# Scaling and turning the first token half between the sixth and the seventh product

### What does this kernel compute?

```python
# first block
x = x + conv_ffn(rms_norm(x, norm_ffn_g), ffn_w_up, ffn_conv_w, ffn_conv_b, ffn_w_down)
# second block begins with a norm of that x
xn = rms_norm_2(h, norm1_g)
proj = xn @ w_in
...
hn = rms_norm_2(h, norm2_g)
ff = jnp.square(jax.nn.relu(hn @ w_ff1))
h = h + ff @ w_ff2
hg = rms_norm_2(h, norm3_g)
ple_gate = jax.nn.sigmoid(hg @ w_ple_gate + b_ple_gate)
```

### Which lines change?

On TensorE, `norm_half(0)` of the norms n3 and n5 moves from behind the seventh product of the last chunk to in front of it (and the ring of PSUM banks is reordered accordingly). On VectorE, both halves-of-the-first-half scalings come ahead of the additions of P7, `lows(0)` and the low part of the next stage's first slab come between the additions of P7 and those of P4. On ScalarE, `evict(0)` comes right after the squares of the first two tiles, ahead of the high part of the next stage's first slab. In the second block's feed-forward part, in every chunk, the low part of B11 (`split(n + 1)`) is made before T1 (`sum1`) instead of after it.

```diff
 def down_parts(c):            # TensorE, first block; part_products(c) alike, with norm("n5", 4)
...
                 for m in range(m, len(PARTS)):
+                    if last and m == len(PARTS) - 1:
+                        norm("n3", 2)
                     products(m, part_slab(m), range(pairs))
...
-                ring[:] = list(range(NB))
+                ring[:] = [4, 5] + ring + [0, 1]
...
 def act_norm(n, gain, tag=None):            # ScalarE
...
                 for t in range(NT):
-                    if t == NT - 1:
+                    if t == NT - 1 and tag not in ("ffn1", "ffn2"):
                         evict(0)
                     added(t)
                     square(t, n)
                     if tag in ("ffn1", "ffn2") and t == 1:
+                        evict(0)
                         split(stage_slabs[stages.index(tag)] + 1)
...
 def dve_norm(n, gain, tag=None):            # VectorE
...
                     add_part = dve_ffn1() if tag == "ffn1" else dve_ffn2()
+                    made(0)
+                    made(1)
                     for m in (5, 6):
+                        if m == 6:
+                            lows(0)
+                            split(stage_slabs[stages.index(tag)] + 1)
                         for t in range(2):
                             add_part(len(F1.pairs) - 1 if tag == "ffn1" else CHUNKS - 1, m, t)
-                            if m == 5:
-                                made(t)
-                    split(stage_slabs[stages.index(tag)] + 1)
+                    made(2)
+                    made(3)
+                    split(stage_slabs[stages.index(tag)] + 2)
+                    lows(1)
+                    return
...
 def dve_ffn2():            # VectorE, second block
...
                         if j == 3:
                             sum2(c)
+                            split(n + 1)
                             sum1(c)
-                            split(n + 1)
                         first_tile(i)
```

More of the change, by code:

```diff
@@ L1279, in pe_ffn2 @@
                     part_products(c)
-                ring[:] = list(range(NB))
+                ring[:] = [4, 5] + ring + [0, 1]
             def part_products(c):
                 for m, (name, f, group, source, t0, cols) in enumerate(PARTS):
+                    if c == CHUNKS - 1 and name == "P4":
+                        norm("n5", 4)
                     n = len(slabs)
@@ L1342, in _ @@
                 "ssm": pe_ssm, "gates1": pe_gates1,
-                "wout1": lambda: (pe_wout("wo1", "w_out", 8, 8192), norm("n2", 1)), "ffn1": lambda: (pe_ffn1(), norm("n3", 2)),
+                "wout1": lambda: (pe_wout("wo1", "w_out", 8, 8192), norm("n2", 1)), "ffn1": lambda: pe_ffn1(),
                 "convin": pe_convin, "band": pe_band, "sgu": pe_sgu, "gla": pe_gla, "gates2": pe_gates2,
-                "wout2": lambda: (pe_wout("wo2", "w_out_2", 16, 0), norm("n4", 3)), "ffn2": lambda: (pe_ffn2(), norm("n5", 4)), "ple": pe_ple,
+                "wout2": lambda: (pe_wout("wo2", "w_out_2", 16, 0), norm("n4", 3)), "ffn2": lambda: pe_ffn2(), "ple": pe_ple,
             }
@@ L2484, in dve_norm @@
                 made(NT - 1)
-                split(stage_slabs[stages.index(tag)] + 2 if tag in ("ffn1", "ffn2") else slab_of[tag, 0, 1] + 2)
+                split(slab_of[tag, 0, 1] + 2)
                 lows(1)
```

### What does the profiler show before the change?

The page is one execution under the profiler, slowest core; times in us unless marked ns, Lnnn a source line. Parts: engine busy times, 40 slices in busy tenths (PEclk is TensorE's granted clock), DMA queues, the critical chain, the costliest instruction groups (busy, mean ns, idle before and its releaser), DMA issues.

```text
span 1990.7 us, 24000 instructions
## 1 busy us (share of the span) xinstructions
PE 1961.1 (99%) x9572; PEld 1617.1 (81%) x9572; DVE 1319.5 (66%) x1817; ACT 938.7 (47%) x1293; POOL 109.6 (6%) x120
## 2 busy tenths in 40 slices
PE   7999999999999999999999999999999999999998
PEld 7887788878888888888888687888888888888876
DVE  6857657577444787878878978743444476858676
ACT  5647543446332645454542635542323463544555
POOL 0004400221000000000010400000000000000000
PEclk9999999999999999999999999999999999999999
DMA  4320022222332342414143122223232335224032
GB/s 137 106 85 23 20 88 85 85 64 85 127 106 85 108 146 64 148 43 148 31 139 106 43 83 98 85 85 98 92 106 85 106 108 168 68 102 138 31 103 78
DMA packets 164509, 184.47 MB, mean 93 GB/s; under 512 B 6823, under 2 KB 125862, under 8 KB 164398
## 3 DMA queue, kind: packets, MB, share of 16 engines
q1 hardware_dynamic: 161070, 175.03, 27.7%
q10 hardware_dynamic: 2624, 5.78, 0.9%
q0 software_dynamic: 704, 2.13, 0.4%
HBM read 180.81 MB, written 2.12 MB: 92 GB/s over the span
## 4 chain that ended last, share of the span: by engine, by line
PE 93%; DVE 4%; ACT 2%; issue 1%; DMA 0%; POOL 0%; DVEq 0%; SPq 0%; ACTq 0%; POOLq 0%
PE ps L572 28%; PE ps L574 28%; PE ps L573 28%; PE ps L696 2%; PE ps L731 2%; PE ps L712 1%; PE ps L768 1%; DVE WL L2290 1%; PE ps L957 1%; ACT HH L1699 0%; DMA W<-in_w_in_dram 0%; DVE arena_r L3299 0%; DVE slots_r L2290 0%; DVE arena L3228 0%; ACT WH L1626 0%
## 5 line engine op out<-in xcount | busy, mean ns | idle before, releaser
L572 PE MATMUL ps<-HH,WH 128*128 128x512 f32 (+1 forms) x1464 | 559.8, 382 | 4.4 <-DVE HL L2437 4.1
L573 PE MATMUL ps<-HL,WH 128*128 128x512 f32 (+1 forms) x1464 | 556.8, 380 | 0.0
L574 PE MATMUL ps<-HH,WL 128*128 128x512 f32 (+1 forms) x1336 | 507.1, 380 | 0.0
L2290 DVE TENSOR_TENSOR WL<-W,WH 128x2048 fp32r<-128x2048 f32 (+2 forms) x142 | 321.5, 2265 | 274.6 <-ACT WH L1626 273.8
L1626 ACT ACTIVATE WH<-W 128x2048 fp32r<-128x2048 f32 (+2 forms) x143 | 268.5, 1879 | 147.6 <-PE ps L574 39.9
L572 PEld LDWEIGHTS ps<-HH,WH 128*128 128x128 f32 x1464 | 275.5, 188 | 58.6 <-DVE HL L2437 2.6
L573 PEld LDWEIGHTS ps<-HL,WH 128*128 128x128 f32 x1464 | 275.5, 188 | 51.5 <-issue 0.2
L574 PEld LDWEIGHTS ps<-HH,WL 128*128 128x128 f32 x1336 | 251.4, 188 | 47.4
L572 PE MATMUL ps<-WH,arena_r 128*128 128x512 f32 (+1 forms) x562 | 218.9, 390 | 2.6 <-DVE slots_r L2290 2.0
L574 PE MATMUL ps<-WH,arena_r 128*128 128x512 f32 (+1 forms) x562 | 218.3, 388 | 0.0
L572 PE MATMUL ps<-WH,HH 128*128 128x512 f32 x352 | 139.6, 397 | 1.6 <-DVE HL L2437 1.5
(11 more groups left out here) (410 smaller groups left out, 2740.1 us busy)
## 6 DMA issues: line engine op xcount, KB each, us to landing
W<-in_w_in_dram SPq DMA_DIRECT2D x50, 1024.0 KB, 5.2
W<-in_ffn_w_up_dram SPq DMA_DIRECT2D x44, 512.0 KB, 5.2
arena<-in_w_ff_dram SPq DMA_DIRECT2D x18, 1024.0 KB, 5.5
W<-in_w_gate_dram SPq DMA_DIRECT2D x16, 1024.0 KB, 5.1
W<-in_w_ff_dram SPq DMA_DIRECT2D x14, 1024.0 KB, 5.3
arena<-in_ffn_w_down_dram SPq DMA_DIRECT2D x12, 768.0 KB, 8.7
W<-in_w_out_dram SPq DMA_DIRECT2D x8, 1024.0 KB, 5.0
W<-in_w_branch_dram SPq DMA_DIRECT2D x8, 1024.0 KB, 5.0
```

What stands on the lines that cost most here:

```text
L572: pe.matmul(out_, st[0], mv[0], start=first, stop=False, skip_group_check=chained)
L573: pe.matmul(out_, st[0], mv[1], start=False, stop=False, skip_group_check=chained)
L574: return pe.matmul(out_, st[1], mv[0], start=False, stop=last, skip_group_check=chained)
L2290: dve.tensor_tensor(low[:, 0:n], raw[:, 0:n], plain(WH[:, j % RING, 0:n]), ALU.subtract).then_inc(slab_lo, 1)
```

### How long did it take before?

| what | value |
|---|---|
| time, median of 3 (1991.1 to 1992.21) | 1992.2 us |
| the profiled execution: time, span | 1992.47 us, 1990.7 us |
| granted TensorE clock, mean of the span | 0.998 |
| TensorE busy, share of the span | 1961.1 us, 99% |
| VectorE, ScalarE busy | 1319.5 us, 938.7 us |
| high part of a slab on ScalarE (L1626), mean of one | 1.88 us |
| low part of a slab on VectorE (L2290), mean of one | 2.27 us |
| addition of one product into X (L3007, L3332), median | 0.684 us, 0.683 us |
| waits of TensorE's matmuls (L572) for VectorE's low parts of the second block's feed-forward weights, 1640 to 1925 us | 1.5 us (L2290 into slots_r) and 0.6 us (L2290 into WL) |

### What did the forecast say?

TensorE, busy for 99% of the span, was taken as the bound, so only its gaps count. Terms 2.5 - 0.8 + 2.0 = 3.7 us more gave 1995.9 us, with a range of 1989.5 to 1998.5.

### Faster or slower?

The kernel needs nearly the same time, 0.24% more.

The changed kernel takes 1997.45 us (median of 8 runs) against 1992.3 us of the kernel before (8 runs): the ratio is 1.0024, with a 95% interval of 1.0015 to 1.0033. It is slower by 5.15 us. Of the runs of the experiments further down, two lie far outside (3319.09 and 8895.0 us, of 11 each) and are left out of the ratios.

The account below looks back on a forecast made before the run.

Parts of the forecast that it names:

- Norm behind the first block: After the first block's feed-forward part: transposes wait some 2 us, slab's high part behind eight roundings; next stage 2.5 us later.
- The first product's low part first: Second block's chunks: P1's 0.92 us wait goes, but P2 starts 0.6 us later; over three to four chunks 2 us lost.
- the chain that the forecast named: Second block's chunks: T1 2.2 us later blocks ScalarE's relu and B21's high part; forms and T4 about 1.9 us later.
- Norm behind the second block: Second block's end: longer P7 (5.4 us) has scaled tiles in time; slab ready at 1923.8 against 1924.7, 0.8 us gained.
- The strongest way to the other side: T1's delay fits the slack, first-product waits (2.1 us) are gained, first block's slab is not late: about 1988.5 us.

Follow-up runs that it names:

- another kernel with the same code in this part: Norms moved alone, plus the next stage's first slab made ahead of the first token half's roundings behind the first block; 1994.28 us, 1.0012 to the kernel before.

### Why was the prediction right, and where its terms were off?

**Main cause.** The changed kernel is 5.15 us slower (1997.45 against 1992.3 us) for two reasons of about the same size and a small one. First, VectorE makes the low part of B11 (the weights of the first product, P1) ahead of T1 (those of the second, P5): with this line moved alone, the second block's feed-forward part and norm took 2.56 us more, because VectorE then idles 1.38 us for ScalarE's high part of T1, and the low part of B21 reaches the third product, P2, late. Second, the norm behind the first block: with the norms moved alone, the first block's part took 2.13 us more, because the transposes wait 1.73 us for the scaled tile in front of the last product, P4, and the next stage 1.82 us behind P4 for the low part of its first slab (before: 0.34 and 1.16 us). Third, the norm behind the second block, 0.35 us. Behind the first landmark, at 656 us, nothing else in the span moved.

**Norm behind the first block: right, 2.5 us forecast, 2.1 us found.** The forecast was that P4 is held up by some 2 us by transposes that come before their tile, and that the slab's high part behind eight roundings starts the next stage late. Both waits are in the trace. The size was a little off because the eight roundings took 3.03 us instead of the 3.3 us reckoned, and the slab was ready a little earlier. With the slab's two parts put ahead of the roundings and low parts, the wait behind P4 was gone and the next stage started 1.98 us earlier; 1.05 us of that stayed gained, the rest was lost again at the second token half. What the wait of the transposes costs by itself was not tried; it is read from the trace.

**The first product's low part first: right in mechanism, 2.0 us forecast, 2.56 us found.** The forecast was that the gain at P1 is taken back at P2, 0.6 us per chunk, in three to four chunks. It was 0.64 us per chunk (2.56 / 4), and in all four. By the starts of the matmuls P1 had lost 0.83 us in a chunk, and now P2 loses 1.17 us and P5, part way through, 0.27 us, to which the forecast gave no price. The forecast put the blame on T1 coming 2.2 us later and ScalarE being blocked by it, and had T4 1.9 us later; in the last chunk with the line moved alone T4 came 1.76 us later. The run in which ScalarE took the high part from T2, a sum that is ready earlier, and so didn't have to wait for T1, bears this out: no wait at P1, P5 or P2, and the stretch 6.35 us shorter than with the moved line alone. Of the chain that the forecast named, the relu and B21's high part counted for only 0.30 us; the larger link is VectorE's own idle time of 1.38 us ahead of T1's low part.

**Norm behind the second block: wrong, 0.8 us of gain forecast, 0.35 us of loss found.** The step that failed here is "P4 ends near 1923.1, and the late slab is ready at 1923.8, against 1924.7: 0.8 us gained". The first token half did start earlier, by 1.20 us. But the forecast stopped there and took the second token half to be served as before. It was not: its first matmul waited 1.94 us (1.83 us with the norms alone) instead of 0.30 us. The 0.35 us are a small difference between two large ones: another kernel with the same code in this part lost 0.53 us. The load of the stage's second slab waits for P4's end, which the transposes in front of P4 push back, and ScalarE and VectorE do that slab ahead of the second token half. With the token half put ahead of the slab the wait fell back to 0.30 us, and the second block's stretch was 1.22 us shorter than before: the gain forecast for this norm exists, and the order behind it lost it. The Trainium skill's page "TensorE: Matmul & The Clock Gate", section "Architectural detail: the array is 16× 32×32, not 1× 128×128", calls the queues of ScalarE and VectorE strictly first in, first out. The trace agrees: ScalarE idled 1.23 us for the slab's load, rounded the slab, and only then the tokens.

**Sum.** 2.5 - 0.8 + 2.0 = 3.7 us was forecast; 2.14 us in the first block's stretch and 3.00 us in the second's were found. The time of 1995.9 us was 1.55 us too low, nearly all of it the 1.15 us of the norm behind the second block and the 0.56 us of the moved line, less 0.4 us of the first norm (1.15 + 0.56 - 0.4 = 1.3 us): one term was too dear and two were too cheap, so a part of the miss cancels. The largest chance, 0.51, was on a time within 0.2% of before; the measured 0.24% more fell to "slower by over 0.2%", with 0.41, and its interval of 0.15% to 0.33% reaches over that bound. The strongest way to the other side, in which T1's delay fits into the slack and 1988.5 us come out, was no way of this kernel: T1's delay stopped costing time only when ScalarE no longer made P5's high part from T1. That the run with this took 1988.5 us as well is chance, since its norms were those of before.

### What carries over to other kernels?

Where two engines make the two parts of one operand one after the other, an independent instruction that stands between producer and consumer hides the first engine's time; look what fills that gap before you move it, and follow the delay to the next product, not only to the wait that you remove. Work moved ahead in the order of an engine also moves everything behind it: a token half that is served early is worth nothing if a slab, or its load, then stands ahead of the other half. Before work is put in front of a product, check that its input is ready when the product before it ends; behind the short P7 of the first block (4.1 us) it was not, behind the longer one of the second block (5.4 us) it was.

### What did the runs show of the hardware?

**A stop of TensorE costs more than its shown idle time.** PE timeline of the kernel before, at the last chunk's P1:

```profile
1881.56 0.39 PE L574 MATMUL ps<-HH,WL 128*128 128x512 f32 x1
1882.86 0.50 PE L572 MATMUL ps<-WH,arena_r 128*128 128x512 f32 x1 [0.92 <-DVE slots_r L2290]
1883.20 0.39 PE L573 MATMUL ps<-slots_r,arena_r 128*128 128x512 f32 x1
```

Matmuls of this form start 0.227 us apart in a dense stretch. Across this stop the two steps are 1.30 and 0.34 us, so 1.19 us are lost where 0.92 us of idle time are shown, 0.27 us more. Over the four stops at P1 the shown waits are 2.61 us (0.56, 0.57, 0.56, 0.92), and in the run that had none of them (the high part for P5 made from T2) the second block's stretch was 3.79 us shorter: 0.3 us more for each. The Trainium skill's page "Perfetto Trace Analysis", section "Tensor Engine Instruction (MATMUL, LD_WEIGHTS)", says that the profiler estimates the end of a matmul instead of observing it, which fits; here the starts are the safer reading. A short stop can even show no idle time at all: with the low part of B11 moved alone, P5 lost 0.26 to 0.28 us in three chunks with none shown, and by the shown waits alone that kernel would have lost 1.1 us instead of 2.56 us.

**The clock fell once, early, in some executions.** Windows of 56 to 60 and 60 to 64 us (busy time of TensorE, its weight loads, VectorE, ScalarE and GpSimd, granted clock, DMA share, GB/s), kernel before:

```profile
56.00:60.00 4.00, 4.00 (x30) 3.71 (x30) 1.94 (x6) 0.61 (x2) 0.00 (x0) 0.98 0.59 180
60.00:64.00 4.00, 4.00 (x16) 4.00 (x16) 4.00 (x5) 3.27 (x2) 0.00 (x0) 0.59 0.21 82
```

and kernel after:

```profile
60.00:64.00 4.00, 4.00 (x25) 4.00 (x24) 3.51 (x9) 3.52 (x3) 0.00 (x0) 1.00 0.49 192
```

In the execution of before the granted clock lay near its lower level, 1.2 GHz, for most of these 4 us, though TensorE shows as busy throughout. The stretch from 22 to 156 us took 134.2 us there and 132.6 us in the kernel after (1.6 us). TensorE's work in this stretch is the same in both. Of the five kernels of the experiments, two show the fall too (0.62 with the norms alone, 0.61 with the first slab made earlier besides), and the other three do not (1.00). It is one reason why the stretch ahead of the first landmark was left out, and why medians that differ by 1 or 2 us say less than the traces here. What decides it in an execution was not tried.
